# A block-diagonal first DFT stage computed in 64x64 tiles of TensorE

## The edit

Tokens of a class are ordered with b slowest, so that each 128x128 matrix of the first stage has only two nonzero 64x64 blocks, on its diagonal. The first stage multiplies by these blocks alone: four matmuls of 64 rows and 64 columns a class, where the second half of each h = 1 product goes to the other half of the partitions, so the four use the four quadrants of the array. h = 0 and h = 1 go to two banks, a step covers four classes of data (or two of filters) and one ScalarE copy of two banks. The second stage's odd matrices get their rows swapped to match. The order of filter steps in a chunk changes. v and x1 lie in DRAM as (chunk, token, class and channel), which makes a row of 4 KB where there were eight of 512 B.

```diff
-                    pool.dma_start(dst[:, :, i * P:(i + 1) * P].rearrange("j q c -> q j c"), tok[:, n % 2]).then_inc(tok_out[n % 2], 16)
+                    pool.dma_start(dst[i], tok[:, n % 2].rearrange("p j c -> p (j c)")).then_inc(tok_out[n % 2], 16)
...
-        self.dft = low.take("dft_sb", [P, 36, P])
+        self.dft = low.take("dft_sb", [P, 29, P])
...
-        eng.dma_start(self.v[:], self.v_tok.rearrange("j q c -> q j c")[:, :, c * CH:(c + 1) * CH]).then_inc(self.v_in, 16)
+        eng.dma_start(self.v[:].rearrange("p j c -> p (j c)"), self.v_tok[c].rearrange("(a b) n -> b a n", b=8)).then_inc(self.v_in, 16)
...
-    m1 = lambda j, h: dft[:, 2 * j + h, :]
-    m2 = lambda m: dft[:, 16 + (m > 0), :]
+    half = lambda t: slice(64 * t, 64 * t + 64)
+    m1 = lambda j, h, t: dft[half(t), j, half(h)]
+    m2 = lambda m: dft[:, 8 + (0 if m == 0 else 1 + m % 2), :]
...
+    QUADS = [(t, h, t if h == 0 else 1 - t) for h in range(2) for t in range(2)]
+    DATA_BANKS = (6, 4)
...
         of_filter(c + 1, "decay", 2)
-        of_filter(c + 1, "first_filter", 1)
         step("second", q, 0)
         step("second", q, 1)
-        of_filter(c + 1, "first_filter", 2)
+        of_filter(c + 1, "first_filter", 1)
         step("inverse", c, 0)
         step("second", q, 2)
-        of_filter(c + 1, "first_filter", 3)
         step("inverse", c, 1)
...
-        of_filter(c + 1, "first_filter", 4, 5, 6, 7)
+        of_filter(c + 1, "first_filter", 2)
         step("last", c, 0)
         step("last", c, 1)
-        for n in range(4):
+        of_filter(c + 1, "first_filter", 3)
+        for n in range(2):
             step("first", q + 1, n)
...
-                    sync.wait_ge(d_kept, 4 * q + n + 1)
-                    for j in (2 * n, 2 * n + 1):
+                    sync.wait_ge(d_kept, 2 * q + n + 1)
+                    for j in range(4 * n, 4 * n + 4):
...
-                def first_filter(c, j):
-
-                    for i in ([j - 1] if j else []) + ([j] if j + 1 == NJ else []):
-                        sync.wait_ge(f_kept, NJ * c + i + 1)
+                def first_filter(c, n):
+
+                    sync.wait_ge(f_kept, 4 * c + n + 1)
+                    for i in (2 * n, 2 * n + 1):
...
-                    for h in range(2):
-                        last = pe.matmul(ps[:, 2 + n % 2, h * 2 * CH:(h + 1) * 2 * CH], m1(j, h),
-                                         folded[:, n % 4, h].rearrange("p o c -> p (o c)"), start=True, stop=True)
+                    for j in (2 * n, 2 * n + 1):
+                        for t, h, side in QUADS:
+                            last = pe.matmul(ps[half(side), 2 + h, (j % 2) * 2 * CH:(j % 2 + 1) * 2 * CH], m1(j, h, t),
+                                             folded[half(t), j % 4, h].rearrange("p o c -> p (o c)"), start=True, stop=True)
...
-                    for j in (2 * n, 2 * n + 1):
-                        for h in range(2):
-                            last = pe.matmul(ps[:, 6 + n % 2, (2 * (j % 2) + h) * CH:(2 * (j % 2) + h + 1) * CH], m1(j, h), v[:, j, :],
+                    for j in range(4 * n, 4 * n + 4):
+                        for t, h, side in QUADS:
+                            last = pe.matmul(ps[half(side), DATA_BANKS[n] + h, (j % 4) * CH:(j % 4 + 1) * CH], m1(j, h, t), v[half(t), j, :],
                                              start=True, stop=True)
...
-                    act.activation(flat(stage_d[:, 2 * n:2 * n + 2]), ps[:, 6 + n % 2, :], ACT.Copy).then_inc(d_kept, 1)
+                    act.activation(stage_d[:, 4 * n:4 * n + 4].rearrange("p j h c -> p h j c"),
+                                   ps[:, DATA_BANKS[n]:DATA_BANKS[n] + 2, :].rearrange("p h (j c) -> p h j c", j=4), ACT.Copy).then_inc(d_kept, 1)
...
-        return (64 * a[:, None] + 8 * bq[None, :] + j).reshape(-1)
+        return (64 * a[None, :] + 8 * bq[:, None] + j).reshape(-1)
```

More of the change, by code:

```diff
@@ L863, in load_v @@
     def load_v(self, eng, c):
-        eng.dma_start(self.v[:], self.v_tok.rearrange("j q c -> q j c")[:, :, c * CH:(c + 1) * CH]).then_inc(self.v_in, 16)
+        eng.dma_start(self.v[:].rearrange("p j c -> p (j c)"), self.v_tok[c].rearrange("(a b) n -> b a n", b=8)).then_inc(self.v_in, 16)
     def load_x1(self, eng, c):
-        eng.dma_start(self.x1[:], self.x1_tok.rearrange("j q c -> q j c")[:, :, c * CH:(c + 1) * CH]).then_inc(self.x1_in, 16)
+        eng.dma_start(self.x1[:].rearrange("p j c -> p (j c)"), self.x1_tok[c].rearrange("(a b) n -> b a n", b=8)).then_inc(self.x1_in, 16)
     def load_first(self, eng):
@@ L896, in hyena_mix @@
     y_own = high.take("y_own", [P, 2, P])
-    m1 = lambda j, h: dft[:, 2 * j + h, :]
-    m2 = lambda m: dft[:, 16 + (m > 0), :]
-    i1 = lambda m: dft[:, 18 + (m > 0), :]
-    i2 = lambda j, h: dft[:, 20 + 2 * j + h, :]
+    half = lambda t: slice(64 * t, 64 * t + 64)
+    m1 = lambda j, h, t: dft[half(t), j, half(h)]
+    m2 = lambda m: dft[:, 8 + (0 if m == 0 else 1 + m % 2), :]
+    i1 = lambda m: dft[:, 11 + (m > 0), :]
+    i2 = lambda j, h: dft[:, 13 + 2 * j + h, :]
+    QUADS = [(t, h, t if h == 0 else 1 - t) for h in range(2) for t in range(2)]
+    DATA_BANKS = (6, 4)
     flat = lambda ap: ap.rearrange("p a c -> p (a c)") if len(ap.shape) == 3 else ap.rearrange("p a b c -> p (a b c)")
@@ L970, in all_chunks @@
             if pair:
-                step("first_filter", 0, 2 * pair - 2)
-                step("first_filter", 0, 2 * pair - 1)
+                step("first_filter", 0, pair - 1)
         for g in range(8):
@@ L1005, in fold @@
             if n >= 4:
-                eng.wait_ge(f_full, n - 3)
+                eng.wait_ge(f_full, (n - 4) // 2 + 1)
             for h, op in ((0, ALU.add), (1, ALU.subtract)):
@@ L1017, in load_v @@
                 def load_v(c):
-                    sync.wait_ge(d_full, 8 * c)
+                    sync.wait_ge(d_full, 4 * c)
                     mix.load_v(sync, c)
@@ L1032, in first @@
                             sync.wait_ge(back_in[j], 16 * (c + o))
-                    sync.wait_ge(d_kept, 4 * q + n + 1)
-                    for j in (2 * n, 2 * n + 1):
+                    sync.wait_ge(d_kept, 2 * q + n + 1)
+                    for j in range(4 * n, 4 * n + 4):
                         if j in SYNC_CLASSES:
                             regroup_class(sync, j)
-                    if n == 3 and o == 0 and c:
+                    if n == 1 and o == 0 and c:
                         load_x1(c)
-                    if n == 3 and o == 1 and c + 1 == CHUNKS:
+                    if n == 1 and o == 1 and c + 1 == CHUNKS:
                         sync.wait_ge(prod_done, 8 * c)
@@ L1042, in first @@
                             panels.load(sync, u)
-                    if n == 3 and o == 1 and c + 1 < CHUNKS:
+                    if n == 1 and o == 1 and c + 1 < CHUNKS:
                         if c + 2 < CHUNKS:
@@ L1094, in first @@
                             pool.wait_ge(back_in[j], 16 * (c + o))
-                    pool.wait_ge(d_kept, 4 * q + n + 1)
-                    for j in (2 * n, 2 * n + 1):
+                    pool.wait_ge(d_kept, 2 * q + n + 1)
+                    for j in range(4 * n, 4 * n + 4):
                         if j not in SYNC_CLASSES:
@@ L1129, in taps, with first_filter @@
                     last.then_inc(taps_full, 1)
[L1131 to L1135, removed]
-                    for h in range(2):
-                        last = pe.matmul(ps[:, 2 + n % 2, h * 2 * CH:(h + 1) * 2 * CH], m1(j, h),
-                                         folded[:, n % 4, h].rearrange("p o c -> p (o c)"), start=True, stop=True)
+                def first_filter(c, n):
+                    at = 4 * c + n
+                    pe.wait_ge(folded_ready, 4 * at + 4)
+                    if at:
+                        pe.wait_ge(f_kept, at)
+                    for j in (2 * n, 2 * n + 1):
+                        for t, h, side in QUADS:
+                            last = pe.matmul(ps[half(side), 2 + h, (j % 2) * 2 * CH:(j % 2 + 1) * 2 * CH], m1(j, h, t),
+                                             folded[half(t), j % 4, h].rearrange("p o c -> p (o c)"), start=True, stop=True)
                     last.then_inc(f_full, 1)
@@ L1144, in spectrum @@
                             pe.wait_ge(sent_f[s], 16 * NJ // 4 * (c + 1))
-                        pe.wait_ge(f_kept, NJ * (c + 1))
+                        pe.wait_ge(f_kept, 4 * (c + 1))
                     else:
@@ L1152, in first @@
                 def first(q, n):
-                    at = 4 * q + n
                     if q % 2 == 0 and n == 0:
@@ L1158, in first @@
                     if q % 2:
[L1159 to L1164, removed]
-                        for h in range(2):
-                            last = pe.matmul(ps[:, 6 + n % 2, (2 * (j % 2) + h) * CH:(2 * (j % 2) + h + 1) * CH], m1(j, h), v[:, j, :],
+                        pe.wait_ge(r_used, q - 1 + 2)
+                        if n == 0:
```

(38 more changed lines are left out.)

## The computation

```python
def _fft_conv(u, k_f, skip):
    L = u.shape[1]
    U = jnp.fft.rfft(u, n=2 * L, axis=1)
    y = jnp.fft.irfft(U * k_f[None], n=2 * L, axis=1)[:, :L]
    return y + u * skip.astype(jnp.float32)

def _hyena(z_in, conv_w, conv_b, w1, b1, w2, b2, w3, b3, w4, freq, skip):
    zc = _short_conv(z_in, conv_w, conv_b).astype(jnp.float32)
    v, x1, x2 = jnp.split(zc, 3, axis=-1)
    k_f = _hyena_filters(L, w1, b1, w2, b2, w3, b3, w4, freq)   # rFFT of decayed filter taps
    y = x1 * _fft_conv(v, k_f[:, 0], skip[0])
    y = x2 * _fft_conv(y, k_f[:, 1], skip[1])
    return y
```

## Where the time went without the edit

| | before |
|---|---|
| median time of 3 runs, us | 1017.45 (1017.37 to 1020.84) |
| span of the profiled execution, us | 1020.0 |
| TensorE busy, us (share) | 827.0 (81%) |
| VectorE busy | 487.6 (48%) |
| ScalarE busy | 318.0 (31%) |
| GpSimd busy | 95.6 (9%) |
| TensorE records | 4826 |
| DMA packets, MB | 94577, 133.67 |
| granted TensorE clock, medians of the two dies | 0.879, 0.883 |

### One profiled run, no edit

One profiled execution on the slowest core, in us unless ns is written; L12 is line 12 of the kernel. 1 busy time (PEld: TensorE's weight loads), 2 busy tenths in 40 slices (PEclk: granted clock), 3 DMA queues, 4 the chain that ended last, 5 costly groups with the idle time before them and its releaser, 6 DMA issues. The chain is left out here.

```text
span 1020.0 us, 12130 instructions; the slowest of 8 cores (996.3 to 1020.0 us)
## 1 busy us (share of the span) xinstructions
PE 827.0 (81%) x4826; PEld 715.9 (70%) x4826; DVE 487.6 (48%) x577; ACT 318.0 (31%) x441; POOL 95.6 (9%) x158
## 2 busy tenths in 40 slices
PE   3699999999999998799756787797677778766576
PEld 2598889999989886578634676675566657656554
DVE  5824666353798446423305255166075155333454
ACT  6612223243555324423220222232222222211042
POOL 3120000000000000000202102112020020001000
PEclk8599999999999999858877888899898798978688
DMA  7533222356256349435786787885985985782750
GB/s 235 168 94 89 78 82 83 88 159 161 59 137 192 126 132 274 120 121 179 123 109 114 108 164 108 127 177 89 152 164 97 158 151 90 96 139 56 193 227 22
DMA packets 94577, 133.67 MB, mean 131 GB/s; under 512 B 6157, under 2 KB 69241, under 8 KB 92856
## 3 DMA queue, kind: packets, MB, share of 16 engines
q1 hardware_dynamic: 88536, 116.32, 51.4%
q0 software_dynamic: 5984, 16.56, 8.2%
HBM read 82.00 MB, written 6.82 MB: 87 GB/s over the span
## 5 line engine op out<-in xcount | busy, mean ns | idle before, releaser
L1332 DVE TENSOR_TENSOR products<-psum,spectra 128x1024 f32<-128x1024 f32 x48 | 58.8, 1224 | 138.5 <-PE psum L1186 131.7
L120 DVE TENSOR_TENSOR win_split<-win_raw,win_split 128x2048 fp32r<-128x2048 f32 x40 | 91.4, 2289 | 52.4 <-ACT win_split L116 52.4
L1186 PE MATMUL psum<-data_mid,dft_sb 128*128 128x128 f32 x384 | 62.9, 324 | 38.7 <-DMA data_mid<-stage_data 38.5
L116 ACT ACTIVATE win_split<-win_raw 128x2048 fp32r<-128x2048 f32 x40 | 76.3, 1912 | 46.4 <-PE psum L618 25.6
L1149 PE MATMUL psum<-filter_mid,dft_sb 128*128 128x256 f32 x192 | 59.4, 473 | 36.4 <-DMA filter_mid<-stage_filter 36.4
L1186 PEld LDWEIGHTS psum<-data_mid,dft_sb 128*128 128x128 f32 x384 | 57.9, 234 | 42.1 <-issue 42.0
L337 PE MATMUL psum<-xa_high,win_split 128*128 128x512 f32 x192 | 78.3, 408 | 2.7 <-PEq L155 2.7
L1149 PEld LDWEIGHTS psum<-filter_mid,dft_sb 128*128 128x128 f32 x192 | 44.1, 243 | 47.7 <-issue 37.6
L1241 ACT ACTIVATE stage_filter<-psum 128x512 f32<-128x512 f32 x48 | 28.6, 597 | 121.4 <-PE psum L1137 71.1
L594 PE MATMUL psum<-xe_high,win_split 128*128 128x128 f32 (+2 forms) x320 | 60.8, 286 | 3.5 <-DVE win_split L120 3.5
L1166 PE MATMUL psum<-v_chunk,dft_sb 128*128 128x128 f32 x384 | 53.2, 303 | 6.0 <-issue 3.7
(11 more groups left out here) (186 smaller groups left out, 1734.2 us busy)
## 6 DMA issues: line engine op xcount, KB each, us to landing
win_raw<-in_w_in SPq DMA_DIRECT2D x40, 1024.0 KB, 7.7
filter_mid<-stage_filter SPq DMA_DIRECT2D x48, 256.0 KB, 7.9
spectra<-spectra SPq DMA_DIRECT2D x12, 1024.0 KB, 9.5
data_mid<-stage_data SPq DMA_DIRECT2D x60, 128.0 KB, 8.4
decay_chunk<-in_decay SPq DMA_DIRECT2D x6, 1024.0 KB
data_mid<-stage_data POOLq DMA_DIRECT2D x36, 128.0 KB, 7.8
x_tok<-in_x_nat SPq DMA_DIRECT2D x8, 512.0 KB, 8.8
alibi_head<-in_alibi SPq DMA_DIRECT2D x8, 512.0 KB, 4.1
```

The source lines that it names most:

```text
L116: act.activation(self.slot(u)[:, 0, :], self.raw[u % self.n_raw][:], ACT.Copy).then_inc(self.high_done, 1)
L120: dve.tensor_tensor(self.slot(u)[:, 1, :], self.raw[u % self.n_raw][:], self.slot(u)[:, 0, :].bitcast(F32), ALU.subtract).then_inc(self.lo ...
L1186: last = pe.matmul(ps[:, 4 + g % 2, (m % 4) * CH:(m % 4 + 1) * CH], m2(m), mid[:, m, :], start=True, stop=True)
L1332: dve.tensor_tensor(prod.rearrange("p s m c -> p s (m c)"), ps[:, 4 + g % 2, :].unsqueeze(1).to_broadcast([P, 2, 4 * CH]), spec[:, :, 4 * ...
```

## A guess before measuring

Nothing was taken as full all the time: TensorE waits for landings and the DMA engines are nearly full (77.1% for one queue). Terms of -18, +12, +9 and -12 us gave about -9 us: 1008 us, 992 to 1026.

## Measured

New time over old: 1.0153, so slower.

The change made the kernel slower: 1033.17 us (median of 4 runs, 1030.9 to 1041.5) against 1019.14 us (median of 4) for the kernel before on the same chip. In some executions the cores of one die run at a lower clock and the time is some per cent longer (one of the four before took 1087.64 us); the ratios leave these out. The ratio is 1.0153, 95% interval [1.0118, 1.0188], so +15.6 us of 1019 by the ratio.

What follows compares the result with a forecast made beforehand.

Steps and rivals of the forecast that it cites:

- the tiles: First-stage products on TensorE: if four tiles overlap, both groups halve and 104 us become about 55; counted as -18 us.
- the DMA queue: Loads of v and x1 in larger pieces relieve the shared queue; 2 us a chunk should show: -12 us.
- coarser steps: Copies twice as wide (about +0.5 us) and one more regrouping issue (+0.5 us), twelve times: +12 us.
- the late filter step: Last filter step behind the product on returned data: copy and transfer start about 1.5 us later, six times: +9 us.
- What of it lies on the path: Only the data product counts, 3.87 us to about 2.3, twelve times: -18 us; most of the gain turns into waiting.
- The rival way to a slower kernel: Small matmuls held to weight-load pace, tiles gain nothing, coarser steps and late filter step cost 20 us: 1030 us; slower 0.22.

## Afterwards

### Why the prediction was wrong

I predicted 1008 us, about 9 us less than before: 18 off for the tiles, 12 off for the DMA queue, 12 more for coarser steps and 9 more for the late filter step. The change made the kernel 1.5% slower.

**The main cause** that the runs show is the place of the last filter step of each chunk, which the change moves from ahead of the product on the returned data to behind it. With that step alone moved back ahead, the changed kernel took 1.0017 [0.9977, 1.0057] times the kernel before, instead of 1.0153: 13.9 us, give or take 5, beside a loss of 15.6. Behind the product the step delays the filter transfer on which the spectrum waits, and the data product too. From the end of the product on the returned data to the spectrum it was 9.31 us in the changed kernel and 6.24 with the step ahead, where it costs nothing, for TensorE idles there for 3 us. The prediction had this term, "about 1.5 us six times", 9 us; it measured 13.9 us by the timed runs and 3.2 us a chunk in the profiles.

The 13.9 us are not all a loss against the kernel before. There the same stretch took 8.64 us, since the last filter copy waited for a staging buffer and began 0.20 us after the product on the returned data; the change put it 1.12 us after, the experiment 8.87 us ahead. So moving the step ahead also takes away a wait that the kernel before had, and how much of the 15.6 us the move alone cost was not measured. What is shown is that this step and the coarser copies (below) together outweigh all that the change gains: with both mended the kernel took 0.9894 [0.9827, 0.996] times the kernel before.

What I left out of this term was the other side of the move: the emptied gap let TensorE fall to 1.2 GHz. One long run of the untouched product behind it took 5.41 us at a granted clock of 0.52, against 4.27 us at 0.66 before. Filling the gap with repeated matmuls brought 0.8 us a chunk back in a profiled execution.

**The tiles** do what was forecast for TensorE: 53.2 and 51.0 us became 26.7 and 29.6, and I had said about 55 in all. The Trainium skill, "TensorEngine Tiling (Array Packing)", section "Key Properties", says that different tiles can load weights and multiply in parallel; these rows agree.

**What of it lies on the path** was mis-sized: I took 18 us, twelve data products shortened by 1.5 us. With full-width matmuls put back and all else as changed the kernel took 1.0237 times the kernel before, so the tiles give 8.6 us, give or take 5. A product shorter by 1.8 us brought its second stage forward by only 0.69 us in the first convolution. My reading, not tested by a run, is that what follows is paced by the issue of five transfers (5 to 6 us), by their landing, and by the spectrum.

**The relief of the DMA queue** is the step that failed outright: "a quarter of the relief, 2 us a chunk, should show: -12 us". I took it that fewer and larger packets of the loads of v and x1 free the queue for the transfers that TensorE waits for. With that layout of v and x1 alone put into the kernel before, the ratio was 0.9996 [0.9962, 1.0029]. I had priced 512-byte packets at the mean time of all packets (98 ns); taking away a quarter of the packets freed 1.6 us of all engines a chunk, not 8.

**The coarser steps**, copies twice as wide and transfers that start later, were about right: I took 12 us. Splitting each ScalarE copy into two, with the filter step ahead, gained 12.5 us by the ratios (0.9894 against 1.0017, both uncertain by 0.4 to 0.7%) and 5.3 us by the length of a chunk in the profiles.

With the measured sizes the sum is 13.9 for the late step, 5 to 12 for the copies, less 8.6 for the tiles and 0 for the layout: 10 to 18 us slower, where 15.6 was measured. The terms were taken from different kernels, each is uncertain by 5 us or more, and the first holds more than the change cost, so this shows only that they can account for the loss. Two terms of the forecast, 9.4 us too much for the tiles and 12 us for the layout, gave it its sign. The rival way to a slower kernel was named with 1030 us: nearly the time, and half the cause. Its 20 us for coarser steps and the late filter step came out (19 to 26 by the runs); its tiles that gain nothing did not.

What stays open: why, with the step ahead and the copies split, the second stage of the first convolution still begins about 0.4 us later behind its data product than before (14.82 against 14.42 us). Holding back the load of x1 and the filter transfers brought that interval from 15.16 to 14.19 us, so contention has a part in it; but the kernel as a whole was 9 us slower for the hold.

### What to carry to other kernels

Where an engine waits for transfers, a faster stage is worth only what it does to the time at which its transfer is issued: keep the first copy and the first transfer as early as they were (here 1.85 us after the product began, 2.27 after the change), and don't pay for the faster stage with coarser steps. Work that fills a wait belongs in the wait: moved behind the data it was hiding under, it costs its own length, the delay of its transfer, and the clock that it kept up. Look also at when its result is really sent off: a step can stand ahead in the order and still wait for a buffer, as the last filter copy did before this change. Price packets that a change takes away by a run of that change alone, not by the mean of all packets.

### What the runs showed of the hardware

- Four 64x64 fp32 tiles overlap fully enough to double the rate at 128 columns and nearly so at 256: 768 records took 26.7 us (35 ns each) where 384 full ones took 53.2 us (139 ns each), and 384 records took 29.6 us where 192 took 51.0 us.
- An emptied gap cooled an untouched product behind it: after 3.01 us idle, two bursts of 0.7 us and 2.05 us idle its 24 records took 5.41 us at a granted clock of 0.52. In the kernel before, with the gap filled, they took 4.27 us at 0.66. Over all chunks and cores the difference is smaller: 392 to 407 ns a record against 345 to 376.
- Rows of 4 KB instead of 512 B took 24% of the packets away (38198 to 29008) and did not change the time (ratio 0.9996); the share of the DMA engines fell by 2.2 points on the core of these counts, by 0.4 to 3.5 over the eight.
- Transfers held back from one wait came down on the next: the returned data took 9.8 us to land instead of 5.6 (medians on one core).
